# A one-layer hybrid decoder step: moving one tile's top-k search from VectorE to ScalarE, and issuing the first expert step's row gather inside the routing stage

## The chip, the cores and the metric

The kernel runs on one core of one Trainium2 chip. The metric is device time in microseconds (us) of one launch of the whole kernel. All data are float32 except where a name says otherwise.

## The reference, cut to what matters

The layer has many parts (adaLN, an S5 scan, an indexed attention, an output projection, a mixture of 64 experts). Two of them carry the change. The first is the choice of 256 keys per query by indexer score; the second is the expert layer.

```python
def _index_scores(qi, wi, ki):
    dots = jnp.einsum('bthd,bsd->bths', qi, ki).astype(jnp.float32) * IDX_DIM ** -0.5
    return jnp.einsum('bths,bth->bts', jax.nn.relu(dots), wi.astype(jnp.float32)) * N_IDX_HEADS ** -0.5
...
        sc = jnp.where((key_pos[None, :] <= tpos[:, None])[None], sc, -jnp.inf)
        _, idx = lax.top_k(sc, n_sel)
        valid = idx <= tpos[None, :, None]
        return _attend_selected(qb, k[bidx, idx], v[bidx, idx], valid)
...
def _moe_ffn(h, w_router, b_router, w_e1, w_e3, w_e2, w_s1, w_s3, w_s2):
    aff = jax.nn.sigmoid((h @ w_router).astype(jnp.float32))
    _, eidx = lax.top_k(aff + b_router.astype(jnp.float32), TOP_K_EXPERTS)
    ...
    y = lax.map(expert_block, (slot_tok.reshape(n_blocks, MOE_BLOCK), block_e))
    y = y.reshape(n_slots, d) * slot_gate[:, None].astype(h.dtype)
    routed = jax.ops.segment_sum(y, slot_tok, num_segments=n_tok + 1)[:n_tok]
    return routed + _swiglu(h, w_s1, w_s3, w_s2)
```

There are 1024 prompt tokens (8 tiles of 128 queries), 64 sample tokens (8 sequences of 8), 6 experts per token, and a shared expert. Prompt tile i has (i+1)*128 causal keys, so tiles 0 and 1 need no search.

## The kernel before, in words

The kernel is a row of blocks, one program per engine in each, with a barrier between two blocks. Everything inside a block is ordered by semaphores that are written by hand; each engine runs its own instructions in the order in which they are written.

**Index stage** (`index_phase`). TensorE computes the head products of a chunk of at most 512 keys (`dots`), ScalarE applies relu (L1220), and the weighted sum over the four heads is made in one of two ways. For the tiles in `EARLY` VectorE does it (`weigh` in the vector program); for all later tiles TensorE does it (`weigh` in the tensor program, with diagonal weight matrices `dw` from GpSimd) and VectorE copies the result out (`take`). The exact 256th largest score of each row is then found bit by bit on 32-bit keys that are split into a high and a low half. There are three places for that search. For the tiles in `EARLY` VectorE counts keys above a candidate, 32 times, all tiles in one `bit` (L1462 once for each tile, then three small instructions). For the tiles in `SIGNED` ScalarE counts with one Sign activation a bit (`sign_count`, L1553), whose accumulator is read out by a second, short instruction, and GpSimd steps the threshold after each (`sign_step`, L1562 and L1565). Tile 7 (`LATE`) is searched in the next stage. When a search is done, VectorE turns thresholds into a mask (`mark`, L1491 to L1499); for a signed tile this is in `finish`, which waits until all 32 steps of that tile are made.

Between these runs the indexer for the sample tokens. Its cached keys arrive in 8 batches; TensorE turns each (L1384), ScalarE copies it out in two halves (L1233), and after the two halves of a batch ScalarE runs one eighth of all sign counts (`signs`). After every fourth batch TensorE and ScalarE alternate over five products (L1400, L1246, L1408). TensorE may start on the batches only when VectorE has made `wm` (L1314), and the last thing VectorE does in the stage is to copy the sample scores out of PSUM (L1332, L1334), behind the marks of the signed tiles.

**Routing stage** (`route_phase`). TensorE and ScalarE compute the shared expert; VectorE sorts tokens into 128-slot steps. Its last results are `slot_gate`, `slot_tok` (which row each slot of each step reads, L2860) and `slot_add`. SP prefetches the weights of the first three experts (ranks 0 to 2). The stage ends when ScalarE's last store of shared rows has landed.

**Expert stage** (`expert_phase`). For each of some 69 steps GpSimd gathers 128 token rows into one of three buffers `hg` (L3004), TensorE turns them (`turn_rows`, L3112), VectorE and ScalarE each copy half out (L3051), TensorE multiplies by w1 and w3 of two experts (`up`, L3125), the hidden rows are turned (L3151), and TensorE multiplies by w2 (`down`, L3167). GpSimd scatters the result with an accumulating DMA (L3040). Weights go through six queues; SP fetches the next expert of a queue when the step that used it last has been counted (L2991, L2994). Before its first gathers GpSimd loads two small pieces of scratch (L3015) so that the semaphore `added` starts at 32, and waits for them.

## Time and profile before

| | |
|---|---|
| median of 3 runs | 2362.04 us (2360.17 to 2364.34) |
| the profiled execution, its own time | 2364.76 us |
| its span in the profile | 2363.0 us |
| TensorE matmul busy | 1977.9 us (84%) |
| TensorE weight load busy | 1074.4 us (45%) |
| VectorE busy | 882.1 us (37%) |
| ScalarE busy | 596.3 us (25%) |
| GpSimd busy | 454.2 us (19%) |
| TensorE's granted clock, mean | 0.895 of full speed |
| moved by DMA | 401.88 MB, mean 170 GB/s |

The span is the profiled execution from its first to its last record. Busy shares are over the whole span; stages have different limits, so each part of the argument is read in its own stretch of time. In rows, PE is TensorE's matmul side, DVE is VectorE, ACT is ScalarE, POOL is GpSimd. The index stage lies at about 460 to 631 us, the end of routing and the start of the expert stage at about 1380 to 1450 us.

### The profile page before, as it was taken

Reading aid. Unit: us, or ns where it says so; the run is one execution under the profiler, and the core shown is the slowest. Engines: PE = TensorE matmul, PEld = TensorE weight load, DVE = VectorE, ACT = ScalarE, POOL = GpSimd, SP = SyncE. Lnnn points to the kernel's source line nnn. Section 1 sums busy time; section 2 is a strip of 40 time slices with the busy share of each in tenths; the row PEclk is TensorE's granted clock in tenths of the full one; section 3 lists DMA queues with packets and bytes.
Section 4 is the critical chain, followed back from the end, with each engine's and each line's share of the span. In section 5 each row is a group of like instructions: output and inputs, shape, how many; then the busy total and the mean of one; then the engine's idle time right before and its main releaser. Section 6 shows DMA issues by size and latency. Waiting matters only on the chain. (4 is left out here: it accounts for less than half of the span.)

```text
span 2363.0 us, 29707 instructions
## 1 busy us (share of the span) xinstructions
PE 1977.9 (84%) x9088; PEld 1074.4 (45%) x9089; DVE 882.1 (37%) x1931; ACT 596.3 (25%) x1190; POOL 454.2 (19%) x815
## 2 busy tenths in 40 slices
PE   4699969863488769679998959999999999999966
PEld 1466656521176545436765633343333343433322
DVE  6110056499778453236445631111111111111107
ACT  2100013147487722142111101111111111111115
POOL 0220000134211111002331012222222222222210
PEclk8799988975597679889997979999999999999987
DMA  9700020001000055341260367979789888998767
GB/s 367 273 0 1 0 59 3 16 28 36 1 1 1 1 215 215 144 161 58 94 236 21 120 258 236 321 214 321 243 284 354 270 266 307 318 341 296 246 196 279
DMA packets 91744, 401.88 MB, mean 170 GB/s; under 512 B 25833, under 2 KB 32745, under 8 KB 62346
## 3 DMA queue, kind: packets, MB, share of 16 engines
q1 hardware_dynamic: 64578, 296.24, 33.3%
q0 software_dynamic: 25856, 100.18, 14.7%
q10 hardware_dynamic: 1232, 4.46, 0.5%
q8 instruction: 44, 0.72, 0.1%
q14 instruction: 34, 0.28, 0.0%
HBM read 355.41 MB, written 63.95 MB: 177 GB/s over the span
## 5 line engine op out<-in xcount | busy, mean ns | idle before, releaser
L3125 PE MATMUL psum<-wx,hT_x 128*64 128x512 f32 x2208 | 494.8, 600 | 34.7 <-DMA wx<-in_w_e 26.4
L3125 PEld LDWEIGHTS psum<-wx,hT_x 128*64 128x64 f32 x2208 | 183.6, 138 | 345.5 <-issue 345.5
L3051 DVE COPY hT_x<-psum 128x512 f32<-128x512 f32 x69 | 47.7, 692 | 555.8 <-PE psum L3112 555.8
L3167 PE MATMUL psum<-wx,hidT_x 128*64 128x512 f32 x1104 | 252.1, 599 | 1.3 <-ACT hidT_x L3068 1.3
L3068 ACT COPY hidT_x<-psum 128x256 f32<-128x256 f32 x69 | 25.7, 372 | 491.1 <-PE psum L3151 491.1
L2421 PE MATMUL psum<-wx 128*128 128x512 f32 (+1 forms) x288 | 130.9, 615 | 1.4 <-PEq L2099 1.4
L3167 PEld LDWEIGHTS psum<-wx,hidT_x 128*64 128x64 f32 x1104 | 73.2, 136 | 127.9 <-issue 118.2
L3102 DVE TENSOR_SCALAR y_x<-psum,slot_gate 128x512 f32<-128x512 f32 x69 | 51.8, 751 | 194.8 <-PE psum L3167 189.2
L3040 POOL DMA_INDIRECT scr_acc<-y_x,add_idx x69 | 110.6, 1602 | 37.9 <-issue 37.9
L2421 PEld LDWEIGHTS psum<-wx 128*128 128x128 f32 (+1 forms) x288 | 84.6, 297 | 43.3 <-issue 16.6
L3075 ACT ACTIVATE y_x<-psum,slot_gate 128x512 f32<-128x512 f32 x69 | 47.4, 687 | 222.3 <-PE psum L3167 215.9
L3112 PE MATMUL psum<-ident,hg 128*128 128x128 f32 x552 | 74.8, 280 | 23.1 <-DMA hg<-scr_h,gather_idx 23.1
L1776 PE MATMUL psum<-vk,pT 128*128 128x64 f32 x576 | 81.6, 292 | 11.0 <-ACT pT L1652 10.9
L1776 PEld LDWEIGHTS psum<-vk,pT 128*128 128x128 f32 x576 | 78.8, 213 | 14.4 <-ACT pT L1652 14.3
L3004 POOL DMA_INDIRECT hg<-scr_h,gather_idx x69 | 73.4, 1064 | 45.1 <-issue 40.2
L3112 PEld LDWEIGHTS psum<-ident,hg 128*128 128x128 f32 x552 | 69.0, 195 | 24.4 <-DMA hg<-scr_h,gather_idx 24.4
L3035 POOL COPY add_idx<-slot_add 128x1 int32 x69 | 12.3, 178 | 331.0 <-DMA scr_acc<-y_x,add_idx 331.0
L3012 POOL TENSOR_TENSOR spare_x<-spare_x 128x1 f32<-128x1 f32 x138 | 25.9, 188 | 236.9 <-DVE y_x L3102 230.8
L2870 PE MATMUL psum<-wx 128*128 128x512 f32 (+1 forms) x144 | 65.6, 611 | 6.0 <-PEq L85 6.0
L1752 PE MATMUL psum<-kT,qT 64*128 64x512 f32 (+3 forms) x192 | 53.2, 671 | 19.8 <-DVE mx L1663 13.3
L1663 DVE CUSTOM_DVE_ANT_0 sm<-psum,pbias 128x896 f32<-128x896 f32 (+7 forms) x64 | 48.4, 757 | 53.5 <-PE psum L1752 52.7
L1384 PE MATMUL psum<-ident,kx 128*128 128x128 f32 x64 | 16.9, 418 | 56.2 <-ACT kxT L1233 52.3
(695 smaller groups left out, 3169.7 us busy)
## 6 DMA issues: line engine op xcount, KB each, us to landing
wx<-in_w_e SPq DMA_DIRECT2D x201, 1024.0 KB, 8.9
wa<-in_w_ada SPq DMA_DIRECT2D x8, 3072.0 KB, 13.1
xt<-in_x_prompt SPq DMA_DIRECT2D x16, 512.0 KB, 5.2
f<-scr_acc SPq DMA_DIRECT2D x16, 512.0 KB, 11.9
scr_acc<-zero SPq DMA_DIRECT2D x11, 512.0 KB, 16.2
wx<-in_w_out SPq DMA_DIRECT2D x2, 2048.0 KB, 12.2
scr_x<-x POOLq DMA_DIRECT2D x8, 512.0 KB, 3.1
scr_h<-h POOLq DMA_DIRECT2D x8, 512.0 KB, 3.8
```

The costliest lines, as they stand in the source:

```text
L1663: nc.vector.tensor_tensor_reduce(sm[:, n % RING, 0:w], score_banks(n)[:, 0:w], x["pbias"][:, score_off(i):score_off(i) + w], scale, -3e38, ...
L1752: mm = pe.matmul(score_banks(u)[:, c:c + w], t["qT"][rows, 2 * m + h % 2, i * P:(i + 1) * P], t["kT"][rows, m, c:c + w], start=True, stop= ...
L1776: mm = pe.matmul(psum[:, 6 + at % 2, h * HD:(h + 1) * HD], pT[:, n % 2, c], t["v"][:, c, (h // 2) * HD:(h // 2 + 1) * HD], start=(c == 0), ...
L2421: mm = pe.matmul(psum[0:r, 2 * (i % 2) + n, :], mixT[:, k, cols_of(i)], wo[:, k, n * 512:(n + 1) * 512], start=(k == 0), stop=(k == KD - 1))
L2870: mm = pe.matmul(psum[0:n, i % 2, :], mixT[:, k, tile_cols(i)], w13[:, k], start=(k == 0), stop=(k == KD - 1))
L3004: nc.gpsimd.indirect_dma_start(out=hg[:, j], out_offset=None, in_=scr["h2"], in_offset=bass.IndirectOffsetOnAxis(ap=gi[:, j:j + 1], axis=0 ...
L3040: nc.gpsimd.indirect_dma_start(out=scr["acc"], out_offset=bass.IndirectOffsetOnAxis(ap=si[:, j % 2:j % 2 + 1], axis=0), in_=y[:, j % 2], i ...
L3051: copy(hT[:, par, 4 * half:4 * half + 4], psum[:, half, :].rearrange("p (k c) -> p k c", k=4)).then_inc(done, 1)
L3102: nc.vector.tensor_scalar(y[:, par, 512:D], psum[:, 6, :], r["slot_gate"][:, bass.ds(b, 1)], None, ALU.mult).then_inc(y_dve, 1)
L3112: return [pe.transpose(psum[:, k // 4, k % 4 * P:(k % 4 + 1) * P], hg[:, j, k:D:KD], cst["ident"][:]) for k in range(KD)]
L3125: mm = pe.matmul(psum[at, 2 + par, :].rearrange("p (j f) -> p j f", j=2), hT[:, par, k, at], w13[:, :, k], start=(k == 0), stop=(k == KD - 1))
L3167: mm = pe.matmul(psum[at, 5 + c, :], hidT[:, k, at], w2[:, k, c * 512:(c + 1) * 512], start=(k == 0), stop=(k == 1))
```

## The change

Two edits are made together.

1. Tile 4 (640 keys) goes from `EARLY` to `SIGNED`. Its weighted head sum goes from VectorE to TensorE, and its 32 counts from VectorE to ScalarE, with the step on GpSimd and a `finish` of its own. Each of the eight batches of sign counts has 12 instead of 8.
2. The gather of the first expert step is issued by GpSimd at the end of the routing program, as soon as `slot_tok` is written, into a buffer `rows0` of its own that then serves as the first of the three. In the expert stage the two small loads come behind the gathers instead of ahead, with no wait ahead of the gathers, VectorE clears two buffers instead of three, and TensorE does `up` of step 0 before it turns the rows of step 1.

```diff
-EARLY, SIGNED, LATE = (2, 3, 4), (5, 6), (7,)
+EARLY, SIGNED, LATE = (2, 3), (4, 5, 6), (7,)
...
-                               x["find"]["eh" if i == SIGNED[0] else "sel"][:, KEYS - wide:], b)
+                               x["find"][("eh", "sel", "eq")[SIGNED.index(i)]][:, KEYS - wide:], b)
...
             nc.gpsimd.iota(row_i[:], pattern=[[1, P]], base=0, channel_multiplier=0).then_inc(iota_made, 1)
+            nc.gpsimd.memset(r["rows0"][:], 0.0).then_inc(rows0_clear, 1)
+            pool.wait_ge(rows0_clear, 1)
+            pool.wait_ge(slots_made, 1)
+            nc.gpsimd.indirect_dma_start(
+                out=r["rows0"][:], out_offset=None, in_=scr["h2"],
+                in_offset=bass.IndirectOffsetOnAxis(ap=r["slot_tok"][:, 0:1], axis=0),
+                bounds_check=TRASH - 1, oob_is_err=False).then_inc(r["rows0_land"], 16)
...
-            nc.vector.tensor_copy(r["slot_tok"][:, 0:STEPS], filled[:])
+            nc.vector.tensor_copy(r["slot_tok"][:, 0:STEPS], filled[:]).then_inc(slots_made, 1)
...
-        hg = sb("hg", [P, RING, D])
+        hg_rest = sb("hg", [P, RING - 1, D])
+        hg = [r["rows0"][:]] + [hg_rest[:, j] for j in range(RING - 1)]
...
-            for c in range(2):
-                pool.dma_start(spare[:, 2 * c:2 * c + 2], scr["acc"][TRASH:TRASH + P, 0:2]).then_inc(added, 16)
             for j in range(RING):
                 gather_index(j, j)
+            nc.gpsimd.memset(spare[:], 0.0).then_inc(spare_clear, 1)
+            pool.wait_ge(spare_clear, 1)
             pool.wait_ge(idx_put, RING)
-            pool.wait_ge(added, 32)
             pool.wait_ge(hg_clear, 1)
-            for j in range(RING):
+            for j in range(1, RING):
                 gather(j)
+            for c in range(2):
+                if c:
+                    pool.wait_ge(added, 16)
+                pool.dma_start(seed[:, 2 * c:2 * c + 2], scr["acc"][TRASH:TRASH + P, 0:2]).then_inc(added, 16)
...
-            nc.vector.memset(hg[:].rearrange("p r d -> p (r d)"), 0.0).then_inc(hg_clear, 1)
+            nc.vector.memset(hg_rest[:].rearrange("p r d -> p (r d)"), 0.0).then_inc(hg_clear, 1)
...
+            up(0, 0, 0)
             pe.wait_ge(hg_land[1], 16)
-            pe.wait_ge(hT_dve, 1)
-            pe.wait_ge(hT_act, 1)
             turn_rows(1)[-1].then_inc(hT_ps, 1)
-            up(0, 0, 0)
```

On ScalarE, in the index stage, this is the first batch behind its two key copies, before:

```order
 L1233 COPY kxT<-psum 128x512 x2
-L1553 ACTIVATE eh,signed_sum<-hi,signed_nb 128x768
-L1553 ACTIVATE sel,signed_sum<-hi,signed_nb 128x896
-L1553 ACTIVATE eh,signed_sum<-hi,signed_nb 128x768
-L1553 ACTIVATE sel,signed_sum<-hi,signed_nb 128x896
```

and the same place now:

```order
+L1553 ACTIVATE eh,signed_sum<-hi,signed_nb 128x640
+L1553 ACTIVATE sel,signed_sum<-hi,signed_nb 128x768
+L1553 ACTIVATE eq,signed_sum<-hi,signed_nb 128x896
+L1553 ACTIVATE eh,signed_sum<-hi,signed_nb 128x640
+L1553 ACTIVATE sel,signed_sum<-hi,signed_nb 128x768
+L1553 ACTIVATE eq,signed_sum<-hi,signed_nb 128x896
```

An activation over 640 columns has been put ahead of each pair; each of the eight batches has four such groups.

On TensorE, in the same stage, the head products (L1346) and head sums (L1359) of the tiles 4 and 5:

```order
 L1346 MATMUL psum<-kiT,qiT 128x128 x4
+L1359 MATMUL psum<-kxT,dw 128x512 x4
 L1346 MATMUL psum<-kiT,qiT 128x512 x4
+L1359 MATMUL psum<-kxT,dw 128x128 x4
 L1346 MATMUL psum<-kiT,qiT 128x256 x4
+L1372 MATMUL psum<-wT,expand 128x64
 L1359 MATMUL psum<-kxT,dw 128x512 x4
```

Two head sums of tile 4 (512 and 128 keys) have been added on TensorE, and the small product L1372 comes earlier.

On TensorE at the start of the expert stage (`rows` is the new buffer of step 0), before:

```order
L2525 UNCONDITIONAL_BRANCH
L3107 UNCONDITIONAL_BRANCH
L3112 MATMUL psum<-ident,hg 128x128 x16
L2961 TENSOR_LOAD tab
L2961 ISA x2
L2961 TENSOR_LOAD tab
L2961 ISA x2
L3118 REGISTER_ALU
L3119 REGISTER_ALU
L3125 MATMUL psum<-wx,hT_x 64x512 x16
```

and now:

```order
L2525 UNCONDITIONAL_BRANCH
L3119 UNCONDITIONAL_BRANCH
L3124 MATMUL psum<-ident,rows 128x128 x8
L2970 TENSOR_LOAD tab
L2970 ISA x2
L2970 TENSOR_LOAD tab
L2970 ISA x2
L3130 REGISTER_ALU
L3131 REGISTER_ALU
L3137 MATMUL psum<-wx,hT_x 64x512 x16
L3124 MATMUL psum<-ident,hg 128x128 x8
```

The eight transposes of step 1 have moved from ahead of `up` of step 0 to behind it.

## Rows read from the trace of the kernel before

**Rows 1.** Waits, 490 to 640 us: who waited for whom, total, times, longest.

```profile
PE psum L1384 <- ACT kxT L1233: 52.3, 14, 9.3
```

**Rows 2.** ScalarE's timeline: start, duration, instruction, [idle before it].

```profile
515.60 0.58 ACT L1233 COPY kxT<-psum 128x512 f32<-128x512 f32 x1 [6.88 <-PE psum L1384]
...
519.82 0.92 ACT L1553 ACTIVATE eh<-hi,signed_nb 128x768 bf16<-128x768 uint16 x1
...
520.74 1.04 ACT L1553 ACTIVATE sel<-hi,signed_nb 128x896 bf16<-128x896 uint16 x1
...
521.78 0.92 ACT L1553 ACTIVATE eh<-hi,signed_nb 128x768 bf16<-128x768 uint16 x1
...
612.88 1.06 ACT L1246 ACTIVATE rs<-psum 128x512 f32<-128x512 f32 x2
```

**Rows 3.** VectorE's timeline, 514 to 632 us.

```profile
514.63 0.22 DVE L1314 SCALAR_TENSOR_TENSOR wm<-psum,same 128x64 f32<-128x64 f32 x1
...
599.90 0.39 DVE L1491 TENSOR_SCALAR sel<-hi,thr 128x640 bf16<-128x640 uint16 x1
...
605.53 0.33 DVE L1499 TENSOR_SCALAR pbias<-sel 128x640 bf16<-128x640 bf16 x1
612.83 0.15 DVE L1536 TENSOR_SCALAR signed_tlo<-signed_nb 128x1 f32<-128x1 f32 x1 [6.97 <-POOL signed_nb L1565]
...
631.08 0.14 DVE L1334 TENSOR_TENSOR ssc<-psum,tail 64x8 f32<-64x8 f32 x1
```

**Rows 4.** TensorE's timeline in the index stage.

```profile
483.12 3.70 PE L1359 MATMUL psum<-kxT,dw 128*128 128x512 f32 x8
...
503.90 7.13 PE L1359 MATMUL psum<-kxT,dw 128*128 128x512 f32 x16
```

**Rows 5.** GpSimd's timeline, threshold steps: a usual one and a slow one.

```profile
519.41 0.34 POOL L1565 TENSOR_SCALAR signed_nb<-signed_nb,signed_over 128x1 f32<-128x1 f32 x1
...
602.57 1.38 POOL L1565 TENSOR_SCALAR signed_nb<-signed_nb,signed_over 128x1 f32<-128x1 f32 x1
```

**Rows 6.** VectorE's timeline, end of routing and start of the expert stage.

```profile
1385.85 0.20 DVE L2860 CAST slot_tok<-filled 128x84 int32<-128x84 f32 x1
...
1394.12 2.62 DVE L3087 MEMSET hg<- 128x3072 f32 x1 [7.89 <-PEq L2525]
1396.79 0.48 DVE L3088 MEMSET y_x<- 128x512 f32 x1
```

**Rows 7.** GpSimd's timeline, the same place.

```profile
1393.84 1.12 POOL L3015 DMA_DIRECT2D spare_x<-scr_acc  x2 [130.47 <-POOLq L2525]
...
1400.38 1.11 POOL L3004 DMA_INDIRECT hg<-scr_h,gather_idx  x1 [5.00 <-DMA spare_x<-scr_acc]
1401.80 1.01 POOL L3004 DMA_INDIRECT hg<-scr_h,gather_idx  x1 [0.30 <-issue]
```

**Rows 8.** TensorE's timeline at the start of the expert stage.

```profile
1409.63 1.97 PE L3112 MATMUL psum<-ident,hg 128*128 128x128 f32 x8 [20.65 <-DMA hg<-scr_h,gather_idx]
1414.09 1.97 PE L3112 MATMUL psum<-ident,hg 128*128 128x128 f32 x8 [2.49 <-DMA hg<-scr_h,gather_idx]
1415.99 7.83 PE L3125 MATMUL psum<-wx,hT_x 128*64 128x512 f32 x32
1424.08 7.09 PE L3125 MATMUL psum<-wx,hT_x 128*64 128x512 f32 x32 [0.26 <-issue]
...
1448.78 7.09 PE L3125 MATMUL psum<-wx,hT_x 128*64 128x512 f32 x32 [0.41 <-DMA wx<-in_w_e]
```

**Rows 9.** Issue to landing, us: key gathers (L1152), then row gathers (L3004).

```profile
DMA to landing us min/median/max: 4.4/4.5/5.2
...
DMA to landing us min/median/max: 4.1/9.9/14.7
```

**Rows 10.** Stretches: PE, PEld, DVE, ACT, POOL busy (x), granted clock, DMA share, GB/s.

```profile
1394.00:1422.00 28.00, 9.88 (x42) 5.14 (x44) 4.49 (x4) 1.17 (x2) 6.11 (x12) 0.58 0.95 388
1422.00:1436.00 14.00, 13.74 (x68) 5.29 (x64) 1.44 (x3) 1.63 (x4) 0.00 (x0) 1.00 0.45 176
1436.00:1449.00 13.00, 12.31 (x62) 5.13 (x62) 2.12 (x4) 2.32 (x5) 3.52 (x6) 1.00 0.88 298
```

More of the change, by code:

```diff
@@ L2578, in route_phase @@
         change_made, rank_ps, pick_made, pick_ps = (sem(n) for n in ("change_made", "rank_ps", "pick_made", "pick_ps"))
-        aff_clear = sem("aff_clear")
+        aff_clear, rows0_clear, slots_made = sem("aff_clear"), sem("rows0_clear"), sem("slots_made")
         tab, wx_land, w2_land = r["tab"], r["wx_land"], r["w2_land"]
@@ L2949, in expert_phase @@
         gi, si = sb("gather_idx", [P, RING], I32), sb("add_idx", [P, 2], I32)
-        spare = sb("spare_x", [P, 4])
-        hg_land = [sem(f"hg_land{i}") for i in range(RING)]
+        spare, seed = sb("spare_x", [P, 2]), sb("seed_x", [P, 4])
+        spare_clear = sem("spare_clear")
+        hg_land = [r["rows0_land"]] + [sem(f"hg_land{i}") for i in range(1, RING)]
         idx_put, hg_clear = sem("idx_put"), sem("hg_clear")
@@ L3004, in gather @@
                 nc.gpsimd.indirect_dma_start(
-                    out=hg[:, j], out_offset=None, in_=scr["h2"],
+                    out=hg[j], out_offset=None, in_=scr["h2"],
                     in_offset=bass.IndirectOffsetOnAxis(ap=gi[:, j:j + 1], axis=0),
@@ L3111, in turn_rows @@
             def turn_rows(j):
-                return [pe.transpose(psum[:, k // 4, k % 4 * P:(k % 4 + 1) * P], hg[:, j, k:D:KD], cst["ident"][:])
+                return [pe.transpose(psum[:, k // 4, k % 4 * P:(k % 4 + 1) * P], hg[j][:, k:D:KD], cst["ident"][:])
                         for k in range(KD)]
@@ L3379, in hymba_step @@
              "slot_add": sb("slot_add", [P, STEPS], I32), "slot_gate": sb("slot_gate", [P, STEPS]),
+             "rows0": sb("rows0", [P, D]), "rows0_land": new_sem(nc, "rows0_land"),
              "wx_land": [new_sem(nc, f"wx_land{i}") for i in range(2)],
```

## The prediction

> **What bounds the kernel now.** The two edits touch two separate stretches, so I read each by itself: first the waits of the stretch, to see which engine the others wait for, then the timelines of the engines, to see what sits on that chain.
>
> In the index stage the list of waits says that TensorE stood 52.3 us before its key transposes, waiting for ScalarE's key copies [rows 1]. ScalarE's own timeline shows why: from its first key copy at 515.60 to the last sign count, just ahead of 612.88, it runs the copies and 64 sign counts in program order, back to back, with gaps of about a microsecond between key copies [rows 2]. VectorE is done with its three tiles at 605.86 (605.53 + 0.33), stands 6.97 us until GpSimd has made the last step for tile 5, marks tiles 5 and 6, and copies the sample scores; its last instruction ends at 631.22 (631.08 + 0.14) and with it the stage [rows 3]. So the chain is: `wm` on VectorE (514.63) -> ScalarE's copies and signs -> last steps -> two marks -> copies. VectorE's search of tiles 2 to 4 lies beside it, with 7 us of slack.
>
> At the start of the expert stage TensorE stands 20.65 us for the rows of step 0 and 2.49 us more for those of step 1 [rows 8]. These rows are late because GpSimd begins at 1393.84 with two small loads, waits for them, and issues the first gather at 1400.38 only [rows 7]; they arrive some 9 us later. From 1424.08 on TensorE runs step behind step at full clock (24.70 us for two steps up to 1448.78) [rows 8], so what is gained ahead of there can carry to the end.
>
> **Edit 1, the start of the chain.** VectorE loses the head sums of tile 4; TensorE gains two (L1359), which must now run before the sum that stands at 483.12 [rows 4]. A sum over 512 keys takes 3.70 us, one over 128 keys about a quarter of that. Putting them into the holes that TensorE has there, I get the sum of 483.12 at about 482.0, 1.1 us earlier, and the last sum's end 1.1 us earlier too (503.90 + 7.13 = 511.03 becomes 509.9) [rows 4]. VectorE then has one copy-out (0.7) and one `bit`, now 1.7 us, before `wm`: 512.3 instead of 514.63, a gain of 2.3 us [rows 3]. Bounds: 0 (TensorE holds it) and 4.6 (all of the removed VectorE work).
>
> **The sign counts.** A count over 768 columns occupies ScalarE 0.92 us from start to start (519.82 to 520.74), one over 896 columns 1.04 us (520.74 to 521.78) [rows 2]: 0.12 us or a little less per 128 columns. So 640 columns cost about 0.82 us (0.80 to 0.83), and 32 of them 26.2 us. They stand in ScalarE's program between key copies that TensorE waits for [rows 1], and nothing hides them: the gaps of ScalarE lie between two copies, where no sign stands. The Trainium skill, page "ScalarE: Activation LUTs", section "What ACT_TABLE_LOAD costs", gives about 280 ns + 0.833 ns per element for an activation with a pointer bias, with 93 ns of overlap back to back. By it 640 columns cost 0.72 us and the edit 23.0 us; the trace has 0.92 us where this gives 0.83 for 768 columns, since each count also reads its accumulator, so the rows decide.
>
> **GpSimd's steps.** A pair of steps takes about 0.8 us, three pairs 2.4 us, less than a round of counts (0.82 + 0.92 + 1.04 = 2.8 us). A step usually takes 0.34 us but sometimes 1.38 [rows 5], and ScalarE loses some 2.4 us to such waits in this stage. With three tiles in turn a step has 1.9 us instead of 1.0 to be made, so I take 2.0 us of it back (0 to 2.4).
>
> **The end of the stage.** Tile 4 needs a mark of its own. It was done at 599.90 to 605.86, 6.0 us, under ScalarE's counts [rows 3]; now it waits for step 32 and stands on the path: with its threshold copy 6.2 us. It can begin about 1.0 us earlier against the end of the counts than tile 5 could, since it comes first in the round. VectorE's 32 shorter bits (0.8 us each) are worth nothing: they end in a longer wait.
>
> Sum of edit 1: -2.3 + 26.2 - 2.0 - 1.0 + 6.2 = **+27.1 us**, with 24 and 30 as the ends.
>
> **Edit 2.** `slot_tok` is written at 1386.05 [rows 6], and GpSimd has nothing else to do. The gather goes out at 1386.1. No weights move then, so its landing is like that of the key gathers of the same size, 4.4 to 5.2 us [rows 9], near 1391: inside the routing stage, whose end is set by ScalarE's store and does not move. The engines begin the next stage near 1393.8 [rows 6, 7]. TensorE turns the rows of step 0 at once (1.97 us or less, to 1395.8) [rows 8]. VectorE clears two thirds as much (2.62 x 2/3 = 1.75 us, to 1395.9), then `y_x` (0.48), then copies its half of the turned rows (0.7): 1397.1 [rows 6]. `up` of step 0 starts there instead of 1415.99 and ends at 1404.9 with its 7.83 us [rows 8].
>
> GpSimd copies indices and issues gather 1 when the clear is done, at 1396.0. Before, gather 0 was issued at 1400.38 beside the weights and used at 1409.63, 9.25 us later [rows 7, 8]; so gather 1 is there at 1405.3. Eight transposes, copies: `up` of step 1 at about 1407.4, against 1424.08 [rows 8]. That is 16.7 us. The memset of `rows0` and the moved small loads (their wait, 5.00 us [rows 7], now stands behind gathers 1 and 2 and ahead of gather 3, which TensorE needs some 20 us later) are covered.
>
> **What is late next** is the weights. From 1394 to 1422 the queues already ran at 388 GB/s with a DMA share of 0.95 [rows 10]. What TensorE needs for `up` of step 3 is all that was moved from 1394 to 1449 except the first gather (0.5 MB): 28 x 388 + 14 x 176 + 13 x 298 GB/s = 10.9 + 2.5 + 3.9 = 17.2 MB, less 0.5, is 16.7 MB. The hole from 1422 to 1436 (share 0.45) closes. At 388 to 420 GB/s that takes 39.8 to 43.0 us from 1394: 1433.8 to 1437.0. TensorE would be there at 1407.4 + 24.7 = 1432.1 [rows 8]. So 1.7 to 4.9 us are given back; I take 3.7. Sum of edit 2: -16.7 + 3.7 = **-13.0 us**; its ends are -16.7 and -11.8 by these numbers, and I stretch the second to -9, since fetches of the later steps crowd into the same stretch.
>
> **Total:** +27.1 - 13.0 = +14.1 us. The profiled execution took 2364.76 us, so it becomes 2378.9; it lies 2.7 us above the median of the runs, 2362.04, which becomes **2376.1 us**. A change within 0.2% (4.7 us) can't be told from none here.
>
> **Rivals.**
> - *The counts hide in ScalarE's gaps* (ends faster). If TensorE's answers (the 1.3 us between two key copies, the waits around the five products) came while ScalarE counts, the 26.2 us would fall away and edit 1 would cost 0.9 us; with edit 2 the kernel would take about 2350. It decides when over 19 us of the 26.2 are hidden. Against it: copies and counts stand in one program order, the gaps are between copies. Chance 0.05.
> - *The gain of edit 2 is lost to the weights.* If the queues don't catch up, or a fetch that was just in time (0.41 us of wait at 1448.78 [rows 8]) now is late at every step, only 0 to 7 us remain: 2382 to 2389, say 2386. For it: the share 0.87 to 0.95. Against it: fetches are released by TensorE's own progress, so they move with it. Chance 0.12.
> - *GpSimd becomes the pace of the counts.* If many steps took 1.38 us as at 602.57 [rows 5], a round of three pairs would pass 2.8 us; with a third of the steps so, ScalarE would wait some 5 to 8 us more: about 2382. Against it: slow steps come only in spells. Chance 0.08. The Trainium skill, page "SBUF — State Buffer", section "Who interferes with whom", has a GpSimd instruction blocked for the whole of a VectorE instruction that holds the port pair they share. By that rule the slow steps fall under VectorE's marks of tiles 2 and 3, and under the narrowing of tiles 4 to 6; VectorE's counting passes do no harm.
> - *Edit 1 is cheaper or edit 2 better than counted* (start gain of 4.6, weights in time and more overlap): 2362 to 2367, no measurable change. Chance 0.07.
> - The forecast, 2369 to 2383 by its own bounds: 0.68.
>
> **How the numbers follow.** Likeliest 2376.1. To hold 8 in 10 the range takes in the GpSimd rival and the near half of the weights rival, and a little of the cheap side: 2367 to 2386. Faster by over 0.2%: 0.05, the first rival. Within 0.2% (to 2366.8): 0.08. Slower: 0.87.
>
> **What would show it.** Index stage: the first key copy near 513.3; 32 activations over 640 columns; sign counts ending near 635 instead of 613; a wait of VectorE of some 30 us before tile 4's `finish` and another before the narrowing; first prompt scores some 27 us later. Expert stage: all times moved by 27; against the barrier, `up` of step 0 about 3 us behind TensorE's start and no wait of 20 us, a wait for weights of 2 to 5 us at `up` of step 2 or 3. Wrong it would be if VectorE and not ScalarE ended the stage before (then edit 1 saves time), or if the expert stage's end moves less than its start.

## The result, and the profile after

The changed kernel takes 2378.66 us, median of 4 runs (2377.78 to 2381.03), the kernel before 2362.82 us beside it. The ratio is 1.0065, with an interval from 1.0051 to 1.008: 16 us slower, between 12 and 19. The profiled execution took 2379.51 us with a span of 2377.3 us; TensorE's mean granted clock is 0.895 as before.

**Index stage.** The list of waits (490 to 660 us) answers to [rows 1]: TensorE now stands 69.6 us for ScalarE's key copies, where it was 52.3.

```profile
PE psum L1384 <- ACT kxT L1233: 69.6, 14, 11.0
```

ScalarE's timeline answers to [rows 2]. A round of counts is now three activations, 2.76 us from one `eh` to the next (517.49 to 520.25), where two took 1.96; the last round ends at 635.20 instead of 612.88.

```profile
515.15 0.59 ACT L1233 COPY kxT<-psum 128x512 f32<-128x512 f32 x1 [6.21 <-PE psum L1384]
...
517.49 0.83 ACT L1553 ACTIVATE eh<-hi,signed_nb 128x640 bf16<-128x640 uint16 x1
...
518.31 0.92 ACT L1553 ACTIVATE sel<-hi,signed_nb 128x768 bf16<-128x768 uint16 x1
...
519.23 1.03 ACT L1553 ACTIVATE eq<-hi,signed_nb 128x896 bf16<-128x896 uint16 x1
...
520.25 0.82 ACT L1553 ACTIVATE eh<-hi,signed_nb 128x640 bf16<-128x640 uint16 x1
...
635.20 1.06 ACT L1246 ACTIVATE rs<-psum 128x512 f32<-128x512 f32 x2
```

VectorE's timeline answers to [rows 3]: `wm` is 0.9 us earlier, the wait ahead of the first signed mark is 30.70 us instead of 6.97, three marks stand behind it instead of two, and the last instruction ends at 658.78 instead of 631.22.

```profile
513.72 0.23 DVE L1314 SCALAR_TENSOR_TENSOR wm<-psum,same 128x64 f32<-128x64 f32 x1
...
634.24 0.15 DVE L1536 TENSOR_SCALAR signed_tlo<-signed_nb 128x1 f32<-128x1 f32 x1 [30.70 <-POOL signed_nb L1565]
...
640.41 0.15 DVE L1536 TENSOR_SCALAR signed_tlo<-signed_nb 128x1 f32<-128x1 f32 x1
...
655.22 3.56 DVE L1332 COPY ssc<-psum 64x512 f32<-64x512 f32 x4
658.64 0.14 DVE L1334 TENSOR_TENSOR ssc<-psum,tail 64x8 f32<-64x8 f32 x1
```

TensorE's timeline answers to [rows 4]. The sum that stood at 483.12 is at 483.71: the added sum of tile 4 takes 5.82 us, not 3.70, since it runs at a granted clock of 0.63 (471.90 to 477.80).

```profile
471.95 5.82 PE L1359 MATMUL psum<-kxT,dw 128*128 128x512 f32 x8
...
483.71 3.70 PE L1359 MATMUL psum<-kxT,dw 128*128 128x512 f32 x8
```

**Start of the expert stage.** VectorE's, GpSimd's and TensorE's timelines answer to [rows 6 to 8]. The 20.65 us that TensorE stood for rows are gone.

```profile
1410.58 0.20 DVE L2867 CAST slot_tok<-filled 128x84 int32<-128x84 f32 x1
...
1418.62 1.76 DVE L3099 MEMSET hg<- 128x2048 f32 x1 [7.66 <-PEq L2525]
```

```profile
1411.69 1.12 POOL L2610 DMA_INDIRECT rows<-scr_h,slot_tok  x1 [122.68 <-DVE slot_tok L2867]
...
1421.27 1.04 POOL L3013 DMA_INDIRECT hg<-scr_h,gather_idx  x1 [2.68 <-DVE hg L3099]
```

```profile
1418.16 1.88 PE L3124 MATMUL psum<-ident,rows 128*128 128x128 f32 x8 [4.46 <-PEq L2525]
1421.57 8.85 PE L3137 MATMUL psum<-wx,hT_x 128*64 128x512 f32 x32 [1.53 <-DVE hT_x L3063]
1430.35 1.16 PE L3124 MATMUL psum<-ident,hg 128*128 128x128 f32 x8
1435.17 8.78 PE L3137 MATMUL psum<-wx,hT_x 128*64 128x512 f32 x32 [3.65 <-issue]
...
1449.15 7.09 PE L3137 MATMUL psum<-wx,hT_x 128*64 128x512 f32 x32 [0.29 <-DMA wx<-in_w_e]
...
1461.54 7.09 PE L3137 MATMUL psum<-wx,hT_x 128*64 128x512 f32 x32 [0.39 <-DMA wx<-in_w_e]
```

The stretches show DMA at its limit, and TensorE at the lower of its two levels (1.2 GHz, 0.5) for most of the first 4 us of both early products (0.54 and 0.56 on average), each time after it had stood.

```profile
1421.50:1425.50 4.00, 3.93 (x10) 1.35 (x12) 0.00 (x0) 0.00 (x0) 2.40 (x3) 0.54 1.00 423
1425.50:1430.30 4.80, 4.80 (x24) 1.54 (x20) 0.00 (x0) 0.00 (x0) 0.00 (x0) 1.00 1.01 420
1435.10:1439.00 3.90, 3.83 (x10) 1.43 (x12) 0.00 (x0) 0.00 (x0) 1.96 (x4) 0.56 1.03 416
```

Executions differ by some us ahead of both places, so I measure each edit inside its own stretch: from `wm` to the first prompt score (VectorE, L1663), and from `slot_tok` to the up products of step 3. By that the profile of after shows 148.73 us (513.72 to 662.45) against 120.26 before, +28.5, and 50.96 us (1410.58 to 1461.54) against 62.93, -12.0. That is +16.5 us together, beside +14.75 us in the two executions' own times and +14.3 in their spans. The rest lies outside the two stretches: the changed execution is 0.9 us ahead at `wm` and takes 2.8 us less between the stretches (below), and from the up products of step 3 to the end it takes 1.5 us more.

### The profile page after: what moved, and what is told of

Read it like the earlier page. It is cut to its first block and busy times, and to the rows that moved or that the text cites. A ratio compares the mean times of both kernels' runs of the same rounds, so it can differ in the third digit from the quotient of the medians.

```text
span 2377.3 us, 29809 instructions
## 1 busy us (share of the span) xinstructions
PE 1982.4 (83%) x9104; PEld 1077.1 (45%) x9105; DVE 852.9 (36%) x1868; ACT 620.9 (26%) x1254; POOL 475.3 (20%) x885
## 5 line engine op out<-in xcount | busy, mean ns | idle before, releaser
L3137 PE MATMUL psum<-wx,hT_x 128*64 128x512 f32 x2208 | 497.5, 603 | 41.3 <-DMA wx<-in_w_e 28.4
L2421 PEld LDWEIGHTS psum<-wx 128*128 128x128 f32 (+1 forms) x288 | 84.5, 296 | 43.4 <-issue 16.7
L1776 PEld LDWEIGHTS psum<-vk,pT 128*128 128x128 f32 x576 | 80.7, 217 | 12.1 <-ACT pT L1652 12.0
L3047 POOL COPY add_idx<-slot_add 128x1 int32 x69 | 12.3, 178 | 338.6 <-DMA scr_acc<-y_x,add_idx 336.2
L1384 PE MATMUL psum<-ident,kx 128*128 128x128 f32 x64 | 16.5, 410 | 72.3 <-ACT kxT L1233 69.6
L1752 PE MATMUL psum<-kT,qT 64*128 64x512 f32 (+3 forms) x192 | 51.0, 645 | 24.6 <-DVE mx L1663 12.7
L1663 DVE CUSTOM_DVE_ANT_0 sm<-psum,pbias 128x896 f32<-128x896 f32 (+7 forms) x64 | 48.4, 757 | 51.6 <-PE psum L1752 50.6
L1765 PE MATMUL psum<-ident,sm 128*128 128x128 f32 x288 | 51.6, 312 | 15.6 <-ACT sm L1722 10.3
L498 PE MATMUL psum<-w,hT 128*128 128x512 f32 x128 | 57.4, 612 | 6.9 <-DVE hT L412 6.9
L259 PE MATMUL psum<-wa,cT 128*32 128x512 f32 x192 | 34.6, 878 | 33.6 <-DMA wa<-in_w_ada 33.6
## 6 DMA issues: line engine op xcount, KB each, us to landing
wx<-in_w_e SPq DMA_DIRECT2D x201, 1024.0 KB, 10.2
```

Source lines behind the costliest of these rows:

```text
L498: mm = pe.matmul(bank, hT[:, k, i:SEQ:LC], w[:, k, C_U:C_Q], **flags)
L1663: nc.vector.tensor_tensor_reduce(sm[:, n % RING, 0:w], score_banks(n)[:, 0:w], x["pbias"][:, score_off(i):score_off(i) + w], scale, -3e38, ...
L1752: mm = pe.matmul(score_banks(u)[:, c:c + w], t["qT"][rows, 2 * m + h % 2, i * P:(i + 1) * P], t["kT"][rows, m, c:c + w], start=True, stop= ...
L1765: mm = pe.transpose(psum[:, 4 + g % 2, (c - c0) * P:(c - c0 + 1) * P], sm[:, n % RING, c * P:(c + 1) * P], cst["ident"][:])
L1776: mm = pe.matmul(psum[:, 6 + at % 2, h * HD:(h + 1) * HD], pT[:, n % 2, c], t["v"][:, c, (h // 2) * HD:(h // 2 + 1) * HD], start=(c == 0), ...
L2421: mm = pe.matmul(psum[0:r, 2 * (i % 2) + n, :], mixT[:, k, cols_of(i)], wo[:, k, n * 512:(n + 1) * 512], start=(k == 0), stop=(k == KD - 1))
```

## The experiments

### Each edit alone, and one gather more

`index_only` is the kernel before with the first two hunks of the diff. `expert_only` is the changed kernel without them. `expert_two` adds to `expert_only` a second gather in the routing stage:

```diff
+            nc.gpsimd.indirect_dma_start(
+                out=r["rows1"], out_offset=None, in_=scr["h2"],
+                in_offset=bass.IndirectOffsetOnAxis(ap=r["slot_tok"][:, 1:2], axis=0),
+                bounds_check=TRASH - 1, oob_is_err=False).then_inc(r["rows1_land"], 16)
...
+                if rank == QUEUES - 1:
+                    sp.wait_ge(hT_ps, 3)
                 fetch_down(sp, a, wx, e, rank, w2_land[rank % 2])
...
+             "rows1": wx[:, QUEUES - 1, WLEN - D:], "rows1_land": new_sem(nc, "rows1_land"),
```

> Edit 1 alone (tile 4 searched on ScalarE, the expert stage as before). Theory: the two edits do not touch each other, and ScalarE's 32 extra counts and the extra mark stand whole on the path. In the profile of the change the first prompt score came 27.6 us later (662.45 against 634.89); the two attention stages then took some 2.8 us less than before, for which I have no reason. If those 2.8 us belong to the edit, this runs 24.7 us over the kernel before; if they are chance of one execution, 27.5 us. Rival: the edits interact (the barrier or the clock after a longer index stage), and this is 14 us or less. ScalarE's signs should end near 635, the last VectorE instruction of the stage near 658.8.

> Edit 2 alone (index stage as before). Theory: the expert stage wins what the offsets in the change's trace show, 24.73 us at slot_tok against 12.76 at the up products of step 3: about 12 us, so 2350 to 2351 us. Of the 16.7 us by which the second products could be earlier, some 1.0 goes to the first products and 1.7 to the second ones, both at the lower clock, and 3.6 us more to a gap before the second ones in which TensorE waits for its own sequencer. Rival: the late weights take it back over the following steps, and under 8 us are left at the last transpose.

> Edit 2 alone, and besides the rows of step 1 also gathered while routing ends, into a free piece of the weight buffer; the fetch of the sixth expert's w2 waits until those rows have been turned. Theory A (TensorE waits for rows and for its sequencer behind them): turn_rows(1) follows the first products without a wait, its sequencer runs ahead, the gap of 3.65 us before the second products closes, and the time is 3 to 4.5 us below edit 2 alone. Theory B (the weights bound from there on: 0.94 to 1.01 of the DMA engines' time is busy): step 1 begins earlier, but the up products of step 3 then wait for their weights by as much, and the time is within 1 us of edit 2 alone.

Measured: `index_only` 2391.40 us beside 2361.23 (ratio 1.012, 1.0106 to 1.0135), +30.2 us. `expert_only` 2348.12 (0.9936, 0.9924 to 0.9949), -13.1 us. Their sum, +17.1, is within the interval of the whole (12 to 19): no interaction of the edits shows, and the rival, 14 us or less for `index_only`, falls.

`index_only` is slower than both my numbers, 24.7 and 27.5, though its interval (25 to 32 us) holds the second. Its stretch from `wm` to the first prompt score is 149.73 us (514.87 to 664.60). In the eight profiled kernels whose index stage is that of before, this stretch is 118.84 to 120.26, mean 119.3; the kernel before's own trace is the longest of them. So the edit costs 29.4 us in the one profile and 30.4 in the other. The 2.8 us that seemed to come back in the attention stages do not belong to edit 1: from the first prompt score to `slot_tok` it is 748.13 us in after, 748.16 in `index_only`, and 748.17 in `expert_only`, which has nothing of edit 1; before has 750.96 and `expert_two` 750.76. Over all profiles it lies between 747.7 and 751.0, so it is scatter of executions.

`expert_two` takes 2345.67 us (0.993, 0.9917 to 0.9943). Its median is 2.4 us below that of `expert_only`, but the two intervals overlap, so the times do not decide between theory A (3 to 4.5 us) and theory B (within 1 us). The timeline of `expert_two`, all engines, tells more (ACTq is ScalarE's DMA queue):

```profile
1383.72 0.20 DVE L2872 CAST slot_tok<-filled 128x84 int32<-128x84 f32 x1
...
1386.24 1.01 POOL L2615 DMA_INDIRECT wx<-scr_h,slot_tok  x1 [0.30 <-issue]
...
1387.91 0.51 ACTq L2647 DMA_DIRECT2D scr_acc<-ysh  x1
...
1393.21 1.95 PE L3132 MATMUL psum<-ident,rows 128*128 128x128 f32 x8 [6.37 <-PEq L2525]
...
1396.62 9.61 PE L3145 MATMUL psum<-wx,hT_x 128*64 128x512 f32 x32 [1.46 <-DVE hT_x L3070]
...
1406.16 1.16 PE L3132 MATMUL psum<-ident,wx 128*128 128x128 f32 x8
1408.18 7.09 PE L3145 MATMUL psum<-wx,hT_x 128*64 128x512 f32 x32 [0.86 <-DVE hT_x L3070]
...
1420.47 7.09 PE L3145 MATMUL psum<-wx,hT_x 128*64 128x512 f32 x32 [0.29 <-DMA wx<-in_w_e]
```

The gap before the second products is down from 3.65 to 0.86 us, and the products run at full clock, 7.09 us. But the stage itself starts 9.49 us after `slot_tok` instead of 7.58: the last routing store, issued 4.2 us after `slot_tok` as in `expert_only`, ends the stage, and two gathers lie beside it. It lands 4.8 us after its issue, where in `expert_only` it takes 2.9. Theory A's mechanism holds, then, and the later start takes most of its gain. Theory B's mechanism, a wait for weights in place of the gap, does not show: the wait at step 3 is 0.41 us (0.43 in `expert_only`), and the products of step 3 stay 1.4 us earlier (49.17 against 50.59 us after `slot_tok`). At the end of the span that lead is gone (966.5 us after `slot_tok` against 966.0), in one profile of each.

### The parts of edit 2

`expert_no_reorder` puts `turn_rows(1)` and its waits ahead of `up(0, 0, 0)` again. `no_early_gather` takes the gather out of the routing stage and issues it as the first of three in the expert stage. `expert_direct` has the buffer of `expert_two` for step 1 and issues its gather first of all in the expert stage; `expert_direct_copy` also moves VectorE's first copy:

```diff
+            nc.gpsimd.indirect_dma_start(
+                out=r["rows1"], out_offset=None, in_=scr["h2"],
+                in_offset=bass.IndirectOffsetOnAxis(ap=r["slot_tok"][:, 1:2], axis=0),
+                bounds_check=TRASH - 1, oob_is_err=False).then_inc(hg_land[1], 16)
             for j in range(RING):
                 gather_index(j, j)
...
+            read_hT(dve, nc.vector.tensor_copy, 0, 1, 0, hT_dve)
             nc.vector.memset(hg_rest[:].rearrange("p r d -> p (r d)"), 0.0).then_inc(hg_clear, 1)
             nc.vector.memset(y[:, 0, 512:D], 0.0).then_inc(y_dve, 1)
-            read_hT(dve, nc.vector.tensor_copy, 0, 1, 0, hT_dve)
```

> Edit 2 alone, but TensorE turns the rows of step 1 before the first products, as in the kernel before. In the profile of edit 2 alone (expert_only) the rows of step 1 are there 12.0 us after the first turn. Theory: TensorE then stands from the first turn until then, the first products begin near +14 us and the second ones near +22.2 instead of +16.75, at full clock; with 12.3 us to the third instead of 13.8 that leaves 3.9 us lost to the order. About 4 us slower than edit 2 alone. Rival (the order does not matter since weights bound the next steps): within 1 us of edit 2 alone.

> Edit 2 without its gather in the routing stage: all three gathers are issued in the expert stage, ahead of the two seed loads. This prices the seed loads and the order alone. Theory: the gather of step 0 is issued 3.1 us after the stage starts (behind VectorE's clearing), lands 4.5 to 5 us later, the first products begin near +12 us against +21.9 in the kernel before and +3.4 in edit 2 alone, the second ones near +21 to +22 against +30. So 7 to 9 us faster than the kernel before and 4 to 6 us slower than edit 2 alone: more than half of edit 2's gain is the seed loads' place. Rival: the early gather carries the gain, and this is within 3 us of the kernel before.

> Edit 2, and the gather of step 1 is the first thing GpSimd issues in the expert stage, 3 us earlier than in edit 2, into a free piece of the weight buffer that is cleared during routing. In the run with that gather issued in the routing stage, the expert stage began 9.5 us after slot_tok instead of 7.6, and inside the stage 3.3 us were won by the third products. Theory: the gather beside the last routing store delayed the stage's end, and the order of TensorE's own sequencer does the rest, so that this keeps the 3.3 us without the 1.9: stage start 7.6 us after slot_tok, third products 27.0 to 27.6 us after the stage's start instead of 30.6, time 3 to 4 us below edit 2 alone. Rival: the later start in that run was chance, and this is no better than it, 1 to 2.5 us below edit 2 alone.

> As the one before, and VectorE copies its half of the first turned rows before it clears the two buffers and y, not behind. In edit 2 alone TensorE waits 1.47 us for VectorE's copy, which stands behind 2.2 us of clearing; ScalarE's copy ends 0.75 us sooner. Theory: the first products begin 0.7 us earlier and the whole is 0.7 us below the one before, which is at the edge of what can be measured; its profile should show it. Rival: the gather of step 2 now waits for a clearing that is 0.7 us later and the rows of step 2 come late: no gain.

Measured, with the times after `slot_tok` at which TensorE's timeline has the first turn and the up products of steps 0 to 3 (the last column is what step 3 gained on the kernel before):

| kernel | median us, ratio (interval) | first turn | up 0 | up 1 | up 2 | up 3 | gained |
|---|---|---|---|---|---|---|---|
| before | 2361.23 beside the first two of the experiments, 2361.89 beside the others | 23.8 | 30.1 | 38.2 | 50.5 | 62.9 | |
| after | 2378.66 | 7.6 | 11.0 | 24.6 | 38.6 | 51.0 | 12.0 |
| `expert_only` | 2348.12, 0.9936 (0.9924 to 0.9949) | 7.6 | 11.0 | 24.3 | 38.2 | 50.6 | 12.3 |
| `expert_two` | 2345.67, 0.993 (0.9917 to 0.9943) | 9.5 | 12.9 | 24.5 | 36.8 | 49.2 | 13.8 |
| `expert_no_reorder` | 2354.38, 0.9965 (0.9952 to 0.9978) | 7.6 | 21.9 | 30.7 | 42.9 | 55.4 | 7.6 |
| `no_early_gather` | 2356.41, 0.9979 (0.9971 to 0.9988) | 19.7 | 22.5 | 34.4 | 46.7 | 59.1 | 3.9 |
| `expert_direct` | 2347.77, 0.9944 (0.9931 to 0.9957) | 7.6 | 11.0 | 22.0 | 36.2 | 48.6 | 14.3 |
| `expert_direct_copy` | 2345.69, 0.9928 (0.9916 to 0.9941) | 7.6 | 10.3 | 22.0 | 36.0 | 48.4 | 14.5 |

- The order of turn and products is worth 4.8 us at step 3 (12.3 against 7.6), 6.3 by the medians. Theory (about 4) held, a little low.
- Without the early gather 3.9 us of the gain are left at step 3, 5.5 by the medians. I had said 7 to 9, the rival at most 3. The early gather is worth 8.5 us at step 3, over two thirds of the gain: in that the rival is right and I was not, though 5.5 lies between the two numbers. What I missed is in TensorE's timeline of `no_early_gather`: the row gathers now go out together with the weights, and the first lands late, so that TensorE turns it 12.1 us after the stage's start, not 8: it is issued 3.2 us after the start, as I had said, but takes 8.9 us to land, where the early gather of `expert_only` takes 4.0.

```profile
1404.66 1.97 PE L3119 MATMUL psum<-ident,rows 128*128 128x128 f32 x8 [16.60 <-DMA rows<-scr_h,gather_idx]
...
1407.46 9.92 PE L3132 MATMUL psum<-wx,hT_x 128*64 128x512 f32 x32 [0.83 <-DMA wx<-in_w_e]
```

- `expert_direct` starts its stage at 7.58 us again, so the later start in `expert_two` came with its second gather. At up 1 it is 2.3 us ahead of `expert_only`, at up 2 and 3 still 2.0; I had said 3.3 at up 2 and 3 to 4 us in the time. The medians (2347.77 and 2348.12) do not tell the two apart. At up 2 a new wait has taken the missing part. Here TensorE stands over two microseconds for weights (its timeline, then the stretch around that wait):

```profile
1403.88 7.09 PE L3145 MATMUL psum<-wx,hT_x 128*64 128x512 f32 x32 [1.45 <-DVE hT_x L3070]
...
1418.10 7.09 PE L3145 MATMUL psum<-wx,hT_x 128*64 128x512 f32 x32 [2.23 <-DMA wx<-in_w_e]
```

```profile
1403.00:1418.00 15.00, 12.00 (x58) 4.93 (x58) 2.35 (x5) 2.27 (x6) 2.63 (x7) 1.00 1.02 416
```

- The early copy moves up 0 by 0.6 us, and up 2 waits 2.00 us for weights all the same: 0.2 us are left at step 3. The medians of the two (2.1 us apart) do not tell them apart.

So the order in which limits come is: rows, then TensorE's sequencer and clock, then, from some 36 us after `slot_tok` on, the weights.

### The weights ahead of the third products

`expert_up_first` adds another order of SP's first fetches to `expert_direct_copy`:

```diff
+            for rank, ups in ((3, True), (4, True), (3, False), (5, True), (4, False), (5, False)):
```

> As the run with the direct gather and VectorE's copy first (2345.7 us), and SP fetches the sixth expert's w1 and w3 ahead of the w2 of the fifth (order: w1/w3 of ranks 3 and 4, w2 of 3, w1/w3 of 5, w2 of 4 and 5). In that run's profile the third products come 36.0 us after slot_tok with 2.0 us of waiting for weights, while the DMA engines are 1.01 busy. Theory (the weights bound the third products from here on, by bytes alone): one megabyte less ahead of them is worth more than the 2.0 us, so the wait falls to the usual 0.3, third products 34.0 to 34.5 us after slot_tok, and the time is 1 to 2 us less if the products after them do not wait in their place. Rival: the bytes are owed in any case, and the fourth and fifth products wait 2 us instead: the same time.

Measured: 2346.89 us (0.9942, 0.9927 to 0.9956) beside 2345.69: no difference that can be told. At up 2 the wait fell from 2.00 to 1.64 us only, not to 0.3, and at up 3 it rose from 0.43 to 1.08: the wait is spread over the steps, much as the rival said (TensorE's timeline, up products of steps 1 to 3):

```profile
1403.85 7.09 PE L3147 MATMUL psum<-wx,hT_x 128*64 128x512 f32 x32 [0.87 <-DMA wx<-in_w_e]
1417.49 7.09 PE L3147 MATMUL psum<-wx,hT_x 128*64 128x512 f32 x32 [1.64 <-DMA wx<-in_w_e]
...
1430.57 7.09 PE L3147 MATMUL psum<-wx,hT_x 128*64 128x512 f32 x32 [1.08 <-DMA wx<-in_w_e]
```

### What the counts cost

`narrow_counts` is the changed kernel with `wide = P if i == 4 else wide` ahead of the count, `before_narrow` the kernel before with `wide = 5 * P`. `balance` exchanges tiles 4 and 5 in the kernel before (waits, offsets and weights follow a tile's place in the order instead of its number):

```diff
-EARLY, SIGNED, LATE = (2, 3, 4), (5, 6), (7,)
+EARLY, SIGNED, LATE = (2, 3, 5), (4, 6), (7,)
```

> The changed kernel (both edits) with ScalarE's 32 counts of tile 4 over the first 128 columns only instead of 640. This leaves out part of the search of tile 4; everything else stands. It prices the columns. Theory (ScalarE's own time sets the end): a count costs 512 x 0.83 ns = 0.43 us less, 32 of them 13.6 us, less up to 1 us of waits for GpSimd's steps that come back: 12.5 to 13.6 us below the changed kernel, so 2365 to 2366 us. Rival (with three tiles it is GpSimd's 96 pairs of steps that pace ScalarE): 5 us less or under.

> The kernel before with ScalarE's counts of tiles 5 and 6 over 640 columns each instead of 768 and 896. This leaves out part of their search. ScalarE's counts are 384 columns a pair shorter, 0.32 us, 10.2 us in all. It asks why the exchange of tiles 4 and 5 (3.4 us less of counts on ScalarE) changed nothing. Theory: with two tiles, ScalarE's shorter counts turn into waits for GpSimd's steps, as the exchange's profile shows (4.3 us of such waits against 2.4), and VectorE's own search is 7.0 us from being the end in any case; 2 to 5 us faster than before. Rival (only VectorE's longer search ate the exchange's gain): the full 7.0 us of VectorE's wait goes, 6.5 to 7.5 us faster.

> The kernel before with tiles 4 and 5 exchanged: VectorE searches tiles 2, 3 and 5, ScalarE tiles 4 and 6. Nothing of edit 2. ScalarE's 32 counts are 128 columns shorter, which at 0.83 ns a column is 3.4 us; one of the two marks behind them is 1.2 us shorter. VectorE's 32 counts are 128 columns longer, 875 - 742 = 133 ns each, 4.3 us, and the mark of its third tile 1.2 us; it had 6.97 us of waiting for the steps. Theory (ScalarE's counts set the end, as the change's trace shows): 2 to 4.5 us faster than before. Rival (VectorE is as long as ScalarE, so that its own search becomes the end): no change to 2 us slower.

The two narrow kernels choose other keys and so other experts (`narrow_counts` makes 2304 up products instead of 2208), and their whole times, 2405.37 and 2368.78 us, say nothing of the edit. They are read from `wm` to the first prompt score.

`narrow_counts`: 137.03 us (513.64 to 650.67) against 148.73, -11.7 (-12.7 against `index_only`). Its counts take 392 ns instead of 817, which is 13.6 us for 32, and ScalarE's waits for GpSimd's steps grow from 0.4 to 1.8 us. About the theory's number (12.5 to 13.6), and the rival of 5 us falls: ScalarE's columns set the pace with three tiles.

`before_narrow`: 113.36 us (514.39 to 627.75) against 120.26, -6.9, and VectorE has no wait left ahead of its first signed mark. All of VectorE's 6.97 us went, as the rival said, and my theory (2 to 5 us) was low. Against 119.3, the mean of the eight, it is only -6.0 (in `expert_only` VectorE's wait is 6.07 us), so the rival's number rests on the one trace. It was right that not all columns count: ScalarE's signs end at 605.10 instead of 612.98, 7.9 us earlier and not 10.2.

`balance`: 2361.21 us (0.9995, 0.9986 to 1.0004), no change; I had said 2 to 4.5 us faster, and the rival "no change" has it right but not its reason, for VectorE still waits 3.46 us for the steps. ScalarE's own timeline has the reason:

```profile
518.74 1.03 ACT L1554 ACTIVATE sel<-hi,signed_nb 128x896 bf16<-128x896 uint16 x1
519.67 0.19 ACT L1554 ACTIVATION_READ_ACCUMULATOR sel<-hi,signed_nb 128x1 f32 x1
519.76 0.82 ACT L1554 ACTIVATE eh<-hi,signed_nb 128x640 bf16<-128x640 uint16 x1
...
520.69 1.04 ACT L1554 ACTIVATE sel<-hi,signed_nb 128x896 bf16<-128x896 uint16 x1
```

and GpSimd's, for tile 6 between its two counts:

```profile
519.96 0.30 POOL L1563 TENSOR_SCALAR signed_over<-signed_sum,signed_least 128x1 f32<-128x1 f32 x1 [0.29 <-ACT sel L1554]
520.35 0.30 POOL L1566 TENSOR_SCALAR signed_nb<-signed_nb,signed_over 128x1 f32<-128x1 f32 x1
```

A tile's own chain, from count to count, is count, read-out of the accumulator, two steps: 1.95 us for 896 columns (518.74 to 520.69). A round cannot be shorter than the longest tile's chain, nor than the sum of the counts. Before, both were 1.96 (520.74 to 522.70 for tile 6), so shortening the other tile gives almost nothing: a batch without waits takes 7.83 us in `balance` and 7.91 before, 0.6 us in eight batches where I had reckoned 3.4. In `before_narrow` the chain of 640 columns is 1.74. With three tiles the sum, 2.78, is the larger, and then every column counts. The other part of `balance` is its last batch, which takes 10.71 us: VectorE's mark of tile 5 lies beside it (603.36 to 610.15), and GpSimd's steps are slow there (see the last section). In `before_narrow` it is 10.33 instead of 6.98.

### Another order of the counts

`ahead_order` is the changed kernel with

```diff
+        lag = {4: 0, 5: 0, 6: 4}
+        sign_order = [(i, turn - lag[i]) for turn in range(32 + 4) for i in SIGNED if 0 <= turn - lag[i] < 32]
```

> The changed kernel (both edits) with another order of the same 96 counts: tile 6 runs four bits behind tiles 4 and 5, so that its last four counts stand alone at the end and tile 4's search is done some 8 us before ScalarE's last count. It tests whether the mark of tile 4 (6.17 us) stands on the path because all three searches end together. Theory: VectorE gets the mark of tile 4 and a part of that of tile 5 done beneath the last counts, 8 us, and the four lone counts wait 0.9 us each for their steps, 3.6 us: 4.4 us below the changed kernel, between 2 and 6. Rival: the lone counts wait longer, or the order of the keys' readiness stalls ScalarE at the start, and nothing is won or a little lost.

Measured: 2386.29 us (1.01, 1.0085 to 1.0115), 7.6 us above the changed kernel (the intervals do not overlap), where I had said 4.4 below. From `wm` to the first prompt score it is 154.97 us against 148.73. The marks of tiles 4 and 5 did go beneath the counts (the second ends at 650.73, the last count at 650.02). But a lone count waits 1.5 to 1.9 us for its steps, not 0.9 (7.0 us in all), ScalarE waits three times for VectorE's narrowing, 5.0 us together, and its last count ends at 650.0 instead of 635.2. Then something else is last: TensorE and ScalarE still owe the sums of the second half of the keys, and VectorE's timeline has it waiting for them.

```profile
661.72 3.56 DVE L1333 COPY ssc<-psum 64x512 f32<-64x512 f32 x4 [2.93 <-PE psum L1409]
```

From ScalarE's last count to that wait's end it is 11.7 us (650.02 to 661.72). In the changed kernel the three marks take 20.0 us behind the last count (635.20 to 655.22), so by these two traces an order of the counts could take at most 8.3 us from the path there, as long as those products stand behind the last count.

## Why the prediction was right

The forecast was +14.1 us, from +27.1 and -13.0. Measured: +15.8 for the whole, +30.2 and -13.1 for the edits alone. Edit 1 went by the mechanism named. In edit 2 the early rows did what was said, but the wait for weights that I had subtracted did not come, and another loss of about the same size did. Of the terms:

- **Start of the chain, -2.3.** Mis-sized, towards the bound that I had given as 0. `wm` is 0.9 us earlier in after, 0.2 later in `index_only`. Over four profiles with edit 1 (513.64 to 514.87) and ten without it (512.94 to 515.27) the means are 514.1 and 514.5: a gain of 0.4, less than the scatter of either group. TensorE's added sum ran at a clock of 0.63, and I had given it the duration of a sum at full clock: the sum of 483.12 moved to 483.71, not to 482.0.
- **The counts, 32 x 0.82 = +26.2.** From start to start a count of 640 columns is 0.82 us, exactly; `narrow_counts` gives the price of a column. A batch of four rounds went from 7.92 us without waits to 11.12, 3.2 us and 25.6 in eight.
- **Waits for steps, -2.0.** ScalarE's waits for GpSimd's steps fell from 2.4 to 0.4 us in the two profiles. In the other profiles that have before's index stage they are 1.2 to 2.4 us, in `index_only` 0.9, so the term is 2.0 at most. Before, these are five waits, all beside VectorE's narrowing or its marks, where GpSimd's steps are slow; elsewhere a round has no wait, since the sum of its two counts is as long as the longest chain.
- **The mark, +6.2, and the earlier begin, -1.0.** Right: 634.24 to 640.41 is 6.17 us, and the first signed mark begins 0.96 us ahead of the last count's end (0.05 before).
- **Edit 1 in all.** Behind `wm` my terms give 26.2 - 2.0 - 1.0 + 6.2 = +29.4 us, and the two profiles show 29.4 and 30.4 against the mean of the eight (28.5 against the trace of before). So +27.1 was 2 to 3 us low, and 1.9 of that is the start of the chain.
- **Edit 2, the second products 16.7 us earlier.** That step failed in size: 13.6 us (38.2 to 24.6 after `slot_tok`). The rows arrived as reckoned: TensorE turned them 1430.35, 12.2 us after the stage began; I had 11.5. What I left out is TensorE itself. Both first products run partly at the lower level, 8.85 us instead of 7.83 and 8.78 instead of 7.09, and between them 3.65 us pass in which TensorE waits for its own sequencer: the trace of after has its register loads and branches one behind another from 1430.36, when the turn of step 1 was let go, to 1435.11. In `expert_two` they take as long (1403.49 to 1408.12), but the first half lies beneath products already issued, and the gap is 0.86 us. Behind a wait for rows, nothing covers them.
- **The weights give back 3.7.** This step failed: in the changed kernel the wait for weights is 0.29 us at step 2 and 0.39 at step 3. TensorE came too late to meet that limit, 3.1 us short at up 1 and 4.8 at up 2 and 3 by its own sequencer and clock, where I had 3.7 us for the weights. The two mistakes cancel, so that -13.0 came out near the measured 12.0 to 13.1 was luck. The limit itself is real: `expert_direct`, which is 2.6 us earlier at up 1 than the changed kernel, stands 2.23 us for weights at up 2, at a DMA share of 1.02, and its up 3 comes 41.1 us behind the stage's start, inside the 39.8 to 43.0 that I had from the bytes.
- **Signs.** The first key copy came at 515.15, not near 513.3, and the wait of 2 to 5 us for weights did not come; the last signs (635), the waits of VectorE (30.7 us, and 28.4 ahead of the narrowing), the first prompt score (27.6 us later) and `up` of step 0 (3.4 us behind TensorE's start) did.
- **Rivals.** Counts hidden in ScalarE's gaps: no, ScalarE's signs end 22.3 us later. Gain lost to the weights: no, 12.0 us are still there at step 3 and 13.1 in the medians. GpSimd as the pace: no with three tiles, the waits fell. In the kernel before, though, the steps are part of the chain that is as long as the round.

Among the fastest of these kernels is `expert_direct_copy`, edit 2 without edit 1, with the gather of step 1 and VectorE's copy issued first: 2345.69 us, ratio 0.9928 (0.9916 to 0.9941), 16 us faster than the kernel before and 33 faster than the changed one. `expert_two` (0.993), `expert_direct` (0.9944), `expert_up_first` (0.9942) and `expert_only` (0.9936) are not told apart from it.

## What to carry to other kernels

Before work is moved to an engine that looks idle, ask whether its idle time has the shape of the work: ScalarE was 25% busy, yet each count stood in one program order with the copies that TensorE waits for, and 26 us of counts cost about 26 us. In a search that steps bit by bit, a round costs the larger of the sum of the counts and the longest single chain (count, read-out, step); only the larger one is worth shortening. And when a wait ahead of TensorE is taken away, price what stood in its shadow: the clock of the first products, the sequencer's own instructions, and the next transfer in line.

## What the runs showed of the hardware

**GpSimd beside VectorE's scans.** GpSimd's threshold steps take 0.30 us. In the traces of before, after, `index_only` and `balance` I sorted them by the VectorE instruction that they overlap most: beside nothing, 243 steps, mean 0.30; beside VectorE's counts, 243 steps, 0.30; beside `scalar_tensor_tensor`, 81 steps, mean 0.50, at most 1.08 (0.63 for the 49 beside one that runs over columns of keys, 0.30 for the 32 beside one of two or three columns); beside the scan of a mark, 8 steps, mean 1.15, at most 1.64. Beside plain `tensor_scalar` (42 steps) the mean is 0.36, at most 0.57, beside `tensor_tensor` (23 steps) 0.33, at most 0.51; a step can also touch the VectorE instruction before or behind. The changed kernel's timeline has such a pair:

```profile
600.53 1.22 DVE L1495 TENSOR_TENSOR_SCAN rank<-one,eq 128x512 uint16<-128x512 f32 x1
600.75 1.12 POOL L1565 TENSOR_SCALAR signed_nb<-signed_nb,signed_over 128x1 f32<-128x1 f32 x1
```

The slow step of [rows 5] lies under such a scan as well. The Trainium skill, page "SBUF — State Buffer", section "Who interferes with whom", says that a VectorE instruction with two SBUF inputs contends with a GpSimd instruction that reads SBUF, and that one with at most one SBUF input, outside the two-port modes, does not. The trace agrees for the scans and the wide `scalar_tensor_tensor`, with 1.15 and 0.63 us against the 0.30 of the counts; what slowed the steps beside `tensor_scalar` was not taken apart. That the shared port is the cause was not tested by an experiment. It bears on the schedule: in `balance` VectorE's marks slid under ScalarE's last batch of counts, which took 10.71 us instead of 7.83.

**One gather beside the last store costs nothing, two cost 1.9 us.** The expert stage starts 7.6 us after `slot_tok` with no gather in the routing stage (`no_early_gather`) and with one (eight kernels), and 9.5 us with two. The last store, issued 4.2 us after `slot_tok` in all of them, lands 2.9 us later with none or one and 4.8 us later with two. Only one profile shows the two; why the store takes longer beside them was not tested.
